# Paged attention: slices in rounds of four, a split ninth slice, joined sums, and page requests in two parts

**Profile.** One profiled execution on the slowest core, in us unless ns is written; L12 is line 12 of the kernel. 1 busy time (PEld: TensorE's weight loads), 2 busy tenths in 40 slices (PEclk: granted clock), 3 DMA queues, 4 the chain that ended last, 5 costly groups with the idle time before them and its releaser, 6 DMA issues.

```text
span 1926.4 us, 34740 instructions
## 1 busy us (share of the span) xinstructions
PE 1845.2 (96%) x15038; PEld 1590.3 (83%) x15038; DVE 1212.0 (63%) x1531; ACT 567.8 (29%) x946; POOL 566.1 (29%) x392
## 2 busy tenths in 40 slices
PE   7999999899998999998998899999999999999998
PEld 7989889876664333347998699999999999999998
DVE  5587676566777677785442856883576276375475
ACT  5323311444553444443120622110021011011026
POOL 2222122240001333323225523333333333333530
PEclk9999999997999999999999999999999999999999
DMA  7211121240003777754123611111111211211202
GB/s 243 52 50 48 43 57 45 43 140 26 1 1 140 290 286 287 287 194 143 45 77 99 230 44 55 45 32 56 55 40 40 60 44 34 61 43 36 87 23 91
DMA packets 162308, 176.75 MB, mean 92 GB/s; under 512 B 21982, under 2 KB 146932, under 8 KB 157772
## 3 DMA queue, kind: packets, MB, share of 16 engines
q1 hardware_dynamic: 146240, 93.54, 16.4%
q0 software_dynamic: 7168, 75.50, 10.3%
q10 hardware_dynamic: 8750, 5.49, 1.0%
HBM read 161.33 MB, written 13.27 MB: 91 GB/s over the span
## 4 chain that ended last, share of the span: by engine, by line
PE 76%; DVE 15%; another core or an unknown queue 3%; issue 3%; ACT 1%; DMA 1%; POOL 1%; ACTq 0%; DVEq 0%; POOLq 0%; SPq 0%
PE PS L799 20%; PE PS L801 20%; PE PS L800 20%; DVE KPT L2283 7%; PE PS L836 3%; PE PS L1014 2%; PE PS L1055 1%; PE PS L881 1%; DVE KRT L2274 1%; PE PS L987 1%; PE PS L1323 1%; PE PS L1325 1%; PE PS L1324 1%; DVE Sst L2011 1%
## 5 line engine op out<-in xcount | busy, mean ns | idle before, releaser
L737 POOL CAST whi<-wraw 128x1024 fp32r<-128x1024 f32 (+4 forms) x142 | 137.3, 967 | 915.4 <-PE PS L801 858.8
L799 PE MATMUL PS<-BH,whi 128*128 128x344 f32 x1152 | 368.9, 320 | 0.0
L800 PE MATMUL PS<-BL,whi 128*128 128x344 f32 x1152 | 367.1, 319 | 0.0
L801 PE MATMUL PS<-BH,wlo 128*128 128x344 f32 x1152 | 367.0, 319 | 0.0
L739 POOL TENSOR_TENSOR wlo<-wraw,whi 128x1024 fp32r<-128x1024 f32 (+4 forms) x142 | 309.3, 2178 | 11.4
L800 PEld LDWEIGHTS PS<-BL,whi 128*128 128x128 f32 x1152 | 216.2, 188 | 0.5 <-issue 0.5
L799 PEld LDWEIGHTS PS<-BH,whi 128*128 128x128 f32 x1152 | 216.2, 188 | 0.5 <-issue 0.5
L801 PEld LDWEIGHTS PS<-BH,wlo 128*128 128x128 f32 x1152 | 216.2, 188 | 0.0
L799 PE MATMUL PS<-XH,whi 128*128 128x344 f32 x528 | 179.6, 340 | 3.2 <-DVE XL L1897 3.2
L800 PE MATMUL PS<-XL,whi 128*128 128x344 f32 x528 | 170.8, 324 | 0.0
L801 PE MATMUL PS<-XH,wlo 128*128 128x344 f32 x528 | 170.7, 323 | 0.0
(11 more groups left out here) (447 smaller groups left out, 3641.0 us busy)
## 6 DMA issues: line engine op xcount, KB each, us to landing
wraw<-in_w_up_dram SPq DMA_DIRECT2D x44, 512.0 KB, 3.7
wraw<-in_w_in_dram SPq DMA_DIRECT2D x20, 512.0 KB, 4.0
wraw<-in_w_down_dram SPq DMA_DIRECT2D x24, 256.0 KB, 2.8
wraw<-in_w_down_dram SPq DMA_DIRECT2D x16, 320.0 KB, 3.2
xt_kept<-XT SPq DMA_DIRECT2D x1, 4128.0 KB, 12.6
XT<-xt_kept SPq DMA_DIRECT2D x1, 4128.0 KB, 14.1
xstage<-in_x_prompt_dram SPq DMA_DIRECT2D x8, 512.0 KB, 9.3
wraw<-in_w_out_dram SPq DMA_DIRECT2D x8, 512.0 KB, 4.1
```

Source lines behind the costliest of these rows:

```text
L737: gp.tensor_copy(hi, raw).then_inc(w_hi_done, 1)
L799: pe.matmul(out, wh[:, t, 0:m], hi[:, tile(t), s], start=(t == first), stop=False)
L800: pe.matmul(out, wh[:, t, 0:m], low, start=False, stop=False)
L801: ins = pe.matmul(out, wl[:, t, 0:m], hi[:, tile(t), s], start=False, stop=(t == last))
```

**Timings so far.**

| what | value |
|---|---|
| median of 3 runs | 1927.36 us (1926.12 to 1927.65) |
| profiled execution, its own time | 1928.25 us |
| its span in the profile | 1926.4 us |
| TensorE busy (matmul) | 1845.2 us, 96% |
| VectorE busy | 1212.0 us, 63% |
| ScalarE busy | 567.8 us, 29% |
| GpSimd busy | 566.1 us, 29% |
| page rows and other software transfers (queue q0) | 75.50 MB |

**Reference program.**

```python
def mla_sample_attention(q_nope, q_rope, c_kv, k_rope, ckv_past, krope_past, w_uk, w_uv):
    q_lat = jnp.einsum('bthn,lhn->bthl', q_nope, w_uk)
    s_past = (jnp.einsum('bthl,bpl->bhtp', q_lat, ckv_past)          # 256 latent columns
              + jnp.einsum('bthr,bpr->bhtp', q_rope, krope_past))    # 32 rotary columns
    ...
    p = jax.nn.softmax(s, axis=-1).astype(c_kv.dtype)
    lat = (jnp.einsum('bhtp,bpl->bthl', p[..., :P], ckv_past) + ...)
    return jnp.einsum('bthl,lhv->bthv', lat, w_uv)

ckv_past = cache_ckv[l, page_table].reshape(db, past_len, KV_LORA)   # 8 x 8192 x 256, float32
kr_past = cache_krope[l, page_table].reshape(db, past_len, MLA_ROPE) # 8 x 8192 x 32, float32
```

**Modification.** Slice seven moves ahead of the turning of the weights, so that slices 0 to 3 and 4 to 7 each fill the four column groups. The last slice, which stands behind the turning, is split by tokens over two column groups. The fourth key transposition becomes two, one for each slice, and only the second stands behind the maximum. The sums take two pieces in one matmul. The copy of the turned weights becomes two halves, and the values begin after the first. A group's pages are requested by three transfers: the rotary rows and the latent rows of partitions 0 to 63 after the maximum of the group four before, and those of partitions 64 to 127 after the first key transposition of the group two before.

```diff
+            KEY_TURNS = 5
             def load_pages(g):
...
                 elif g >= SLOTS:
                     full(gp, ("go", g - SLOTS))
-                at_ = bass.IndirectOffsetOnAxis(ap=idx[:, g:g + 1].bitcast(U32), axis=0)
-                for dst, rows in ((rc, ckv_rows), (rk, kr_rows)):
-                    gp.indirect_dma_start(out=dst[g % SLOTS][:, :, :].rearrange("p t l -> p (t l)"), out_offset=None, in_=rows,
-                                          in_offset=at_).then_inc(page_in[g % SLOTS], 16)
+                    gp.wait_ge(g_max, g - SLOTS + 2)
+                request(g, rk, kr_rows, 0, P)
+                request(g, rc, ckv_rows, 0, P // 2)
+
+            def load_second_half(g):
+                if g >= SLOTS:
+                    gp.wait_ge(kp_turned, KEY_TURNS * (g - 2) + 1)
+                request(g, rc, ckv_rows, P // 2, P)
+
+            def request(g, dst, rows, p0, p1):
+                at_ = bass.IndirectOffsetOnAxis(ap=(idx[0:p1, g:g + 1] if p0 == 0 else idx_high[:, g:g + 1]).bitcast(U32), axis=0)
+                gp.indirect_dma_start(out=dst[g % SLOTS][p0:p1, :, :].rearrange("p t l -> p (t l)"), out_offset=None, in_=rows,
+                                      in_offset=at_).then_inc(page_in[g % SLOTS], 16)
...
                             sequence_values(gp, step, (g - SLOTS) // NG)
+                        if g < GT:
+                            load_second_half(g)
...
             def part_scores(g):
...
-                for n in range(4):
-                    pe.wait_ge(kp_turned, 4 * g + n + 1)
-                    kp = KPT[(4 * g + n) % KSLOTS][:, :]
-                    for l in range(2):
-                        s = 2 * n + l + 1
-                        j = 32 * (s % 4)
-                        for r in range(4):
-                            q4 = slice(32 * r, 32 * r + 32)
-                            ins = pe.matmul(PS[j:j + H, r, :], qlatR[q4, 2 * n + l, b, :], kp[q4, l * 512:l * 512 + 512],
-                                            start=(s < 4), stop=(s > 4), skip_group_check=True, tile_position=(32 * r, j))
-                            if n == 3 and l == 1 and r % 2:
-                                end(ins)
-                    if n < 3:
-                        ins.then_inc(kp_used, 1)
-                    if n == 2 and g:
-                        turn_weights(g - 1)
+                def slice_of(s):
+                    n, l = (s - 1) // 2, (s - 1) % 2
+                    return qlatR[:, 2 * n + l, b, :], KPT[(4 * g + n) % KSLOTS][:, l * 512:l * 512 + 512]
+
+                for s in range(1, 8):
+                    q, kp = slice_of(s)
+                    j = 32 * (s % 4)
+                    if s % 2:
+                        pe.wait_ge(kp_turned, 5 * g + (s + 1) // 2)
+                    for r in range(4):
+                        q4 = slice(32 * r, 32 * r + 32)
+                        ins = pe.matmul(PS[j:j + H, r, :], q[q4, :], kp[q4, :], start=(s < 4), stop=(s in (6, 7)), skip_group_check=True,
+                                        tile_position=(32 * r, j))
+                    if s in (2, 4, 6):
+                        ins.then_inc(kp_used, 1)
+                if g:
+                    turn_weights(g - 1)
+                pe.wait_ge(kp_turned, 5 * g + 5)
+                q, kp = slice_of(8)
+                for r in range(4):
+                    q4 = slice(32 * r, 32 * r + 32)
+                    for c in range(2):
+                        ins = pe.matmul(PS[32 * c:32 * c + H, r, 256 * c:256 * c + 256], q[q4, :], kp[q4, 256 * c:256 * c + 256],
+                                        start=False, stop=True, skip_group_check=True, tile_position=(32 * r, 32 * c))
+                    if r % 2:
+                        end(ins)
 
             def sum_scores(g):
...
-                for r in range(4):
-                    emptied(pe, ("pp", g, r // 2))
+                for half in range(2):
+                    emptied(pe, ("pp", g, half))
                     for j in range(4):
-                        ins = pe.matmul(PS[32 * j:32 * j + 32, uses[key][1][0], r * P:r * P + P], sel32[:, :],
-                                        pieces[:, r, j * P:j * P + P], start=(r == 0), stop=(r == 3), skip_group_check=True)
+                        ins = pe.matmul(PS[32 * j:32 * j + 32, uses[key][1][0], 256 * half:256 * half + 256].rearrange("p (r c) -> p r c", r=2), sel32[:, :],
+                                        pieces[:, 2 * half:2 * half + 2, j * P:j * P + P], start=(half == 0), stop=(half == 1), skip_group_check=True)
...
             def group_values(g):
...
-                emptied(pe, ("gpt", g))
+                pe.wait_ge(half_turned, g + 1)
                 k = uses[key][1][0]
                 for n in range(4):
+                    if n == 2:
+                        emptied(pe, ("gpt", g))
...
-                copy_out(("gpt", g), PTs[g % 2][:, :, :].rearrange("p n k -> p (n k)"), bank(("gpt", g)))
+                full(act, ("gpt", g))
+                act.activation(PTs[g % 2][:, 0:2, :].rearrange("p n k -> p (n k)"), bank(("gpt", g))[:, 0:256], ACT.Copy).then_inc(half_turned, 1)
+                copy_out(("gpt", g), PTs[g % 2][:, 2:4, :].rearrange("p n k -> p (n k)"), bank(("gpt", g))[:, 256:512])
...
             def turn_rope_keys(g):
-                ve.wait_ge(page_in[g % SLOTS], 32 * (g // SLOTS + 1))
+                ve.wait_ge(page_in[g % SLOTS], 48 * (g // SLOTS + 1))
...
             def turn_key_pair(g, n):
...
+                if n == 3:
+                    turn_last_slice(g, 0)
+                    return
...
+            def turn_last_slice(g, l):
+                ve.transpose(KPT[(4 * g + 3) % KSLOTS][:, 512 * l:512 * l + 512].rearrange("p (t c) -> p t c", t=GP),
+                             rc[g % SLOTS][:, :, 192 + 32 * l:224 + 32 * l]).then_inc(kp_turned, 1)
...
             for g in range(GT):
                 if g + 1 < GT:
                     turn_rope_keys(g + 1)
-                    for n in range(3):
+                    for n in range(4):
                         turn_key_pair(g + 1, n)
                 if g and g % NG == 0:
                     sequence_total(g // NG - 1)
                 group_max(g)
                 if g + 1 < GT:
-                    turn_key_pair(g + 1, 3)
+                    turn_last_slice(g + 1, 1)
```

More of the change, by code:

```diff
@@ L101, in build_program @@
         idx = keep("idx", [P, GT], I32)
+        idx_high = keep("idx_high", [P // 2, GT], I32)
         XT0 = top[0]
@@ L241, in build_program @@
         xt_out, xt_back = sem("xt_out"), sem("xt_back")
-        part_zero, kr_turned, kp_turned, kp_used = [sem(n) for n in ("part_zero", "kr_turned", "kp_turned", "kp_used")]
+        part_zero, kr_turned, kp_turned, kp_used, half_turned = [sem(n) for n in ("part_zero", "kr_turned", "kp_turned", "kp_used", "half_turned")]
         g_max, seq_w, seq_wd, seq_l, seq_o = sem("g_max"), sem("seq_w"), sem("seq_wd"), sem("seq_l"), sem("seq_o")
@@ L1912, in _ @@
             full(ve, "idx")
+            ve.tensor_scalar(idx_high[:, :], bank("idx")[P // 2:P, 0:GT], 8.0, rowof[P // 2:P, 0:1], ALU.mult, ALU.add)
             take(ve.tensor_scalar(idx[:, :], bank("idx")[:, 0:GT], 8.0, rowof[:, 0:1], ALU.mult, ALU.add))
@@ L2306, in _ @@
             turn_key_pair(0, 3)
+            turn_last_slice(0, 1)
             step(ve.memset(Oacc[:, NS - 1, 0:KVL], 0.0))
```

**Outcome.** The edit cost 4.6% of the run time.

The changed kernel took 2016.16 us (median of 8 runs, 2011.73 to 2020.30) against 1927.09 us for the kernel before: a ratio of 1.0455, interval 1.0439 to 1.0471. The profiled execution has a span of 2009.4 us.

The account below looks back on a forecast made before the run. It took each group's chain through VectorE's maximum and TensorE as the bound, not transfers: 0.33 us idle, 0.5 us slices, perhaps 0.1 us sums, less some given back, about 0.8 us; over 27 groups 21 us, so 1907 us, range 1894 to 1925.

Parts of the forecast that it names:

- The step that failed: Page transfers in the group loop: 7.45 us a group needs 317 GB/s, under the 328 seen near the stage's start.
- TensorE and the copies save about 0.8 us a group: Group loop: idle, slice work and joined sums shrink, less some given back; 8.24 to 7.45 us, 21 us over 27 groups.
- TensorE's idle time of 0.33 us: Before the turning of the weights: TensorE starts it 0.33 us late, the only idle it can give back.
- the joined sums: Sums on TensorE, two pieces in one matmul: perhaps 0.1 us saved a group.
- The requests hold VectorE's maximum for 2.4 us: Before each group's maximum: GpSimd's page requests hold VectorE; moving them behind it removes up to 2.4 us from the chain.
- The way to the other side: Three requests hold VectorE's transposes or TensorE's signals: 1.2 us more against 0.9 saved, about 1936 us; slower 0.13.

Follow-up runs that it names:

- kernel with four requests to a group: Changed kernel with partitions 32 to 95 in the first latent request, 0 to 31 and 96 to 127 in two requests replacing the second: 2019.60 us.

**Why the prediction was wrong.**

**The measured outcome, 2016.16 us against 1927.09 us, comes from the split of the latent request at partition 64.** It makes the page transfers the limit. From 700 to 820 us the queue of the page requests was busy 76.0% of the time before, and moved 373 GB/s while busy (its bytes over its busy time). After the change it was busy 100.3% at 218 GB/s. A group of 2.36 MB takes about 10.8 us by that rate; in the timeline it took 11.0 us in the mean of ten groups, where it took 8.24 us before. Three runs show the cause from three sides. The split put alone into the kernel before took 2026.99 us, against 1930.39 us without it (214 GB/s while busy). The changed kernel with the two halves joined and issued together behind the maximum took 1921.27 us, 0.9963 of before (0.9948 to 0.9979). And halves of the same 64 partitions each, but the even ones and the odd ones, brought the rate back to 360 GB/s while busy: the low rate belongs to one end of the partitions written by itself.

The Trainium skill states this rule in "SBUF — State Buffer", section "Door 1: The DMA port swizzle (why `[64,N]` ≈ `[32,N]`)": transfers reach SBUF through 16 ports, partitions 0 to 63 reach only 8 of them, and 64 to 127 the other 8, with about 218 GB/s as the limit of 8. The traces agree: 218 GB/s while busy in the changed kernel, 214 with the split alone. The Trainium skill also advises, in "DMA: Bandwidth & Descriptors", section "Rules for kernel authors", against two transfers to disjoint partition halves. Here the split alone cost 5.0% (2026.99 for 1930.39 us, one run).

Point by point:

- *The step that failed: a group of 7.45 us needs 317 GB/s, which is under the 328 seen, so transfers are not the limit.* The 328 GB/s was of requests to all 128 partitions. The sum needed the rate of the requests as the change makes them, and that is 210 to 229 GB/s over the windows from 660 to 900 us. The arithmetic was right for whole requests: with the two requests of before left in place, the changed kernel took 7.52 us a group at 310 to 323 GB/s.
- *TensorE and the copies save about 0.8 us a group, 21 us in all.* Right. With the two requests of before the changed kernel took 1909.23 us, 0.9906 of before (0.9883 to 0.9929), about 18 us, and the group went from 8.24 to 7.52 us. The scores that stand behind the turning of the weights went from 1.07 to 0.64 us, and TensorE's idle time of 0.33 us before the turning went too. Only the joined sums, put at 0.1 us, gave nothing: 1.07 us for 1.06 us.
- *The requests hold VectorE's maximum for 2.4 us, and moving them behind it frees the chain.* The first half fits the kernel before: there the maximum started 2.29 us after the sum's modelled end in a group with requests, and 0.07 us after it in a group without. The second half failed. Once TensorE's part was changed, the maximum started 0.06 us after the sum with the requests at their old moment, so that moving them had no wait left to remove. What the requests cost there is in TensorE's scores: 3.10 us beside requests, 1.87 us in a group of the same kernel without any. Two whole requests moved behind the maximum took 12 us more than left in place (1921.27 for 1909.23 us): the turned weights were then copied only 0.8 us after the second request ended, 1.7 us after the turning's modelled end.
- *The way to the other side: a third request costs one more hold of 1.2 us a group, 1936 us.* The mechanism is there and was sized too small. With the rate restored by halves of tokens on all 128 partitions (357 GB/s while busy), three requests took 1973.81 us, 1.0236 of before (1.0211 to 1.0262). That is 52.5 us more than two whole requests behind the maximum, about 1.9 us for each of the 27 groups. In the group looked at, the copy of the turned weights came 3.1 us after the turning's modelled end, TensorE did 0.06 us of work in 2.5 us, and its granted clock was 0.52, about 1.2 GHz, in the 6 us after, so that values of 1.93 us took 3.64 us; in the group before it the clock had stayed up after as long a wait. In the changed kernel the copy came 0.1 us behind the turning, so this price did not add to that of the transfers there.

What stays open: why, beside requests of GpSimd, a result of TensorE reaches ScalarE or VectorE late. In the kernel before, in the one with two whole requests behind the maximum and in the two with three requests at the full rate, the maximum or the copy began 0.6 to 1.3 us after the last request's end in the groups looked at. But it is no rule: with the requests of before in the changed kernel the maximum started at 762.24 us while a request ran (761.62 to 762.56 us), and in the changed kernel the copy started at 770.09 us while one ran (769.23 to 770.20 us). The modelled ends of matmuls do not tell whether TensorE or its signal is late. No run separates the two.

**What to carry to other kernels.**

Before a transfer is split, ask which part of the partitions each piece writes: split along the free dimension, or by even and odd partitions, and not at partition 64, for requests to one end alone got 214 to 218 GB/s of the 373 that whole ones got. Take the rate for a forecast from transfers of the same shape, never from the whole ones. And count requests on GpSimd as work that TensorE feels: two whole requests behind the maximum took 1921 us, three in either good split 1974 to 1978 us. In the kernel before, a group without requests, near the end of the stage and with hardly any transfers, took 6.49 us (857.51 to 864.00 us) where one with two took 8.24 us.

**What was not expected of the hardware.**

- A request on GpSimd beside TensorE's scores in 32x32 pieces stretches them from 1.87 to 3.10 us, though the profile names nothing that they waited for. In the kernel with two whole requests behind the maximum they took 1.87 us from 761.92 us on, while 328 to 426 GB/s of page traffic ran in each microsecond; so the stretch goes with the issuing and not with the traffic.
- The kernel with four requests to a group took 2019.60 us with its queue busy 77.1% of the time: as long as the one that the transfers bound.
- An indirect transfer can write every second partition at the full rate: 360 GB/s while busy, against 357 with halves of tokens.
